# Second and third layer norms in three parts of one column block; the first gate and up chunk block by block

## The diff under test

`PARTS` gives the second and third norms three parts of one block each. The norm of part p is woven into the residuals of part p + 1. The passes over `w_o` and over the last two groups of `w_down` are three, one block each, and each reads all 16 chunks of weights. The first gate and up chunk (f = 0) run block by block; gate 1 is no longer among them. The second norm's last sums over the partitions stand between the first block of gate 0 and that of up 0. The tiles are planned in the new order, and the output is stored in three parts. The function `down_last` and its first call, three chunks of part 0 together, are as before.

```diff
--- before.py
+++ after.py
@@ -32,7 +32,7 @@
 SB_BASE = 16640
 SB_END = 212736
 
-PARTS = (((0, 3),), ((0, 2), (2, 3)), ((0, 2), (2, 3)))
+PARTS = (((0, 3),), ((0, 1), (1, 2), (2, 3)), ((0, 1), (1, 2), (2, 3)))
 TWO_PI_LO = 6.283185
 MAGIC = 12582912.0
 K1 = 144
@@ -376,9 +376,8 @@
             for mo in range(16):
                 for b in range(b0, b1):
                     grid[mo][b] = tiles.new()
-                if p == 1 and mo == 1:
-                    plan_ln(i, 0)
-        plan_ln(i, 1)
+                if p and mo == 1:
+                    plan_ln(i, p - 1)
 
     t_wo = [[None] * 3 for _ in range(16)]
     plan_parts(1, t_wo)
@@ -392,14 +391,14 @@
             t_g[f] = (tiles.new(), tiles.new(), tiles.new(drains=2))
             t_up[f] = [tiles.new() for _ in BLOCKS]
 
-    t_g[0], t_up[0], t_g[1] = [None] * 3, [None] * 3, [None] * 3
-    FIRST = ((t_g[0], "g", 0), (t_up[0], "u", 0), (t_g[1], "g", 1))
-    for b0, b1 in PARTS[1]:
-        for grid, kind, f in FIRST:
-            for b in range(b0, b1):
-                grid[b] = tiles.new(drains=2 if kind == "g" and b == 2 else 1)
-    t_up[1] = [tiles.new() for _ in BLOCKS]
-    plan_gu(range(2, F0[1]))
+
+    t_g[0], t_up[0] = [tiles.new(), None, None], [None] * 3
+    plan_ln(1, 2)
+    t_up[0][0] = tiles.new()
+    t_g[0][1], t_up[0][1] = tiles.new(), tiles.new()
+    t_g[0][2] = tiles.new(tiles.bank[t_ln[1, 2][0][0]], drains=2)
+    t_up[0][2] = tiles.new(tiles.bank[t_ln[1, 2][1][0]])
+    plan_gu(range(1, F0[1]))
     for gi in range(NGRP - 2):
         plan_gu(range(F0[gi + 1], F0[gi + 2]))
         for mo in range(16):
@@ -407,6 +406,7 @@
     plan_gu(range(F0[NGRP - 1], FC))
     t_last = [[None] * 3 for _ in range(16)]
     plan_parts(2, t_last)
+    plan_ln(2, 2)
     before = tiles.before
 
     def bank(t):
@@ -796,22 +796,25 @@
                                         rhs=PB[(i - 3) % 4][:, 1, mt * 128:mt * 128 + n], start=(mt == 0), stop=(mt == 1))
                 ins.then_inc(*fill(t))
         pe.wait_ge(*drained(t_o[NA - 1]))
-        linear("wo", KC, 16, OT, t_wo, blocks=PARTS[1][0])
-        linear("wo", KC, 2, OT, t_wo, blocks=PARTS[1][1])
-        ln_sums(1, 0)
-        linear("wo", KC, 16, OT, t_wo, first=2, blocks=PARTS[1][1])
-        ln_sums(1, 1)
+        for p in range(3):
+            linear("wo", KC, 2, OT, t_wo, blocks=PARTS[1][p])
+            if p:
+                ln_sums(1, p - 1)
+            linear("wo", KC, 16, OT, t_wo, first=2, blocks=PARTS[1][p])
 
 
         pe.wait_ge(*w_ready(("g", 0)))
         pe.wait_ge(*w_ready(("u", 0)))
-        first_chunks = [(w_view[kind, 0][:, :, 128 * f:128 * f + 128], grid) for grid, kind, f in FIRST]
-        first_few(first_chunks, 1, 0)
+        first_chunks = [(w_view[kind, 0][:, :, 0:128], grid) for grid, kind in ((t_g[0], "g"), (t_up[0], "u"))]
+        first_few(first_chunks[0:1], 1, 0)
+        ln_sums(1, 2)
+        first_few(first_chunks[1:2], 1, 0)
         first_few(first_chunks, 1, 1)
+        first_few(first_chunks, 1, 2)
 
         def gate_up(gi):
             for f in range(max(F0[gi], 1), F0[gi + 1]):
-                for kind, grid in (("g", t_g[f]), ("u", t_up[f]))[1 if f == 1 else 0:]:
+                for kind, grid in (("g", t_g[f]), ("u", t_up[f])):
                     W = w_view[kind, f // 2]
                     if f % 2 == 0:
                         pe.wait_ge(*w_ready((kind, f // 2)))
@@ -867,12 +870,13 @@
         down_last((0, 1, 2), 0)
         for mo in range(3, 16):
             down_last((mo,), 0)
-        for mo in range(2):
-            down_last((mo,), 1)
-        ln_sums(2, 0)
-        for mo in range(2, 16):
-            down_last((mo,), 1)
-        ln_sums(2, 1)
+        for p in range(1, 3):
+            for mo in range(2):
+                down_last((mo,), p)
+            ln_sums(2, p - 1)
+            for mo in range(2, 16):
+                down_last((mo,), p)
+        ln_sums(2, 2)
 
 
     def evacuate(eng, is_act, out, src):
@@ -1030,16 +1034,17 @@
         def layer_norm(i, grid):
             for mo in range(16):
                 square(i, 0, grid, mo)
-            square(i, 1, grid, 0)
-            square(i, 1, grid, 1)
-            means(i, 0)
+            for p in range(1, 3):
+                square(i, p, grid, 0)
+                square(i, p, grid, 1)
+                means(i, p - 1)
+                for kc in range(KC):
+                    gains(i, p - 1, kc)
+                    if kc + 2 < 16:
+                        square(i, p, grid, kc + 2)
+            means(i, 2)
             for kc in range(KC):
-                gains(i, 0, kc)
-                if kc + 2 < 16:
-                    square(i, 1, grid, kc + 2)
-            means(i, 1)
-            for kc in range(KC):
-                gains(i, 1, kc)
+                gains(i, 2, kc)
 
         def memory_out(kind, b):
 
@@ -1474,17 +1479,18 @@
 
             for mo in range(16):
                 residual(i, 0, grid, mo)
-            residual(i, 1, grid, 0)
-            residual(i, 1, grid, 1)
-            deviations(i, 0)
+            for p in range(1, 3):
+                residual(i, p, grid, 0)
+                residual(i, p, grid, 1)
+                deviations(i, p - 1)
+                for k in range(0, KC, 2):
+                    normalize(i, p - 1, (k, k + 1))
+                    if k + 2 < 16:
+                        residual(i, p, grid, k + 2)
+                        residual(i, p, grid, k + 3)
+            deviations(i, 2)
             for k in range(0, KC, 2):
-                normalize(i, 0, (k, k + 1))
-                if k + 2 < 16:
-                    residual(i, 1, grid, k + 2)
-                    residual(i, 1, grid, k + 3)
-            deviations(i, 1)
-            for k in range(0, KC, 2):
-                normalize(i, 1, (k, k + 1))
+                normalize(i, 2, (k, k + 1))
 
         for mo in range(16):
             residual(0, 0, t_out, mo)
@@ -1740,14 +1746,13 @@
             load(("sv", q), vs[q])
         for b in range(8):
             load(("wo", b), w_o[b])
-        for mo in range(16):
-            chunk_sum(1, 0, t_wo, mo)
-        for mo in range(16):
-            chunk_sum(1, 1, t_wo, mo)
-            if mo == 2:
-                load(("g", 0), w_gate[0])
-            if mo == 4:
-                load(("u", 0), w_up[0])
+        for p in range(3):
+            for mo in range(16):
+                chunk_sum(1, p, t_wo, mo)
+                if p == 2 and mo == 2:
+                    load(("g", 0), w_gate[0])
+                if p == 2 and mo == 4:
+                    load(("u", 0), w_up[0])
 
         def gate_up(gi):
             for b in range(F0[gi] // 2, F0[gi + 1] // 2):
...
```

More of the change, by code:

```diff
@@ L1767, in pool_program @@
                 load(("d", gi, nb), w_down[gi, nb])
-        for p in range(2):
+        for p in range(3):
             for mo in range(16):
```

## The program it belongs to

```python
def layer_norm(x, g, b):
    xf = x.astype(jnp.float32)
    mu = jnp.mean(xf, axis=-1, keepdims=True)
    var = jnp.mean(jnp.square(xf - mu), axis=-1, keepdims=True)
    y = (xf - mu) * lax.rsqrt(var + LN_EPS) * g.astype(jnp.float32) + b.astype(jnp.float32)
    return y.astype(x.dtype)

def cross_attn(h, k, v, w_q, w_o):
    ...                                     # 4 heads over 256 memory tokens
    return o @ w_o

def conv_ffn(h, buf, w_gate, w_up, conv_w, conv_b, w_down):
    ...                                     # gc: causal convolution of width 3 over h @ w_gate
    out = (jax.nn.silu(gc) * (h @ w_up)) @ w_down
    return out, ext[:, -CONV_BUF:]

    ...
    h = layer_norm(ALPHA * x + mix, ln1_g, ln1_b)
    h = layer_norm(ALPHA * h + cross_attn(h, mk, mv, w_q, w_o), ln2_g, ln2_b)
    f, new_conv = conv_ffn(h, conv_buf, w_gate, w_up, conv_w, conv_b, w_down)
    y = layer_norm(ALPHA * h + f, ln3_g, ln3_b)
```

## The kernel as it stood

| | |
|---|---|
| time before, median of 3 runs | 2216.73 us (2215.84 to 2424.22) |
| the profiled execution | 2216.34 us; span of its slowest core, 7, 2214.8 us |
| spans of the 8 cores | 2201.7 to 2214.8 us |
| TensorE matmul, busy | 1893.9 us, 86% of the span |
| VectorE | 1075.0 us, 49% |
| ScalarE | 616.5 us, 28% |
| GpSimd | 338.1 us, 15% |
| chain that ended last | TensorE 72%, VectorE 11%, DMA 10%, issue 4%, ScalarE 2% |

### One profiled run, no edit

How to read it: one execution, slowest core, us unless ns; L and a number is a source line. 1 busy time by engine, 2 the same in 40 slices (tenths; PEclk the granted TensorE clock), 3 DMA queues, 4 the chain that set the end, 5 groups by cost and what they waited for, 6 DMA issues and landing times.

```text
span 2214.8 us, 36467 instructions; the slowest of 8 cores (2201.7 to 2214.8 us)
## 1 busy us (share of the span) xinstructions
PE 1893.9 (86%) x12844; PEld 1156.7 (52%) x12844; DVE 1075.0 (49%) x2312; ACT 616.5 (28%) x1347; POOL 338.1 (15%) x366
## 2 busy tenths in 40 slices
PE   6998423799979986779958997999999999999991
PEld 2454212466655654446635664666666666666660
DVE  6944988522283045543765435334234244343367
ACT  2122432421143143431343330330231132033134
POOL 2014610013310011114310000000000000001331
PEclk9999666799999987669979998999999999999995
DMA  9612100687797489995213334343452434445504
GB/s 167 103 41 48 39 1 11 178 151 132 127 153 129 74 128 172 169 167 107 39 20 71 64 67 67 57 78 56 79 84 49 70 67 71 82 77 83 103 38 125
DMA packets 57601, 196.16 MB, mean 89 GB/s; under 512 B 6032, under 2 KB 13072, under 8 KB 56784
## 3 DMA queue, kind: packets, MB, share of 16 engines
q0 software_dynamic: 44704, 165.64, 45.9%
q1 hardware_dynamic: 12720, 28.19, 4.2%
HBM read 343.81 MB, written 15.49 MB: 162 GB/s over the span
## 4 chain that ended last, share of the span: by engine, by line
PE 72%; DVE 11%; DMA 10%; issue 4%; ACT 2%; POOL 0%; DVEq 0%; ACTq 0%; POOLq 0%
PE psb L822 29%; PE psb L696 16%; PE psb L838 8%; PE psb L857 5%; PE psb L521 5%; DMA wx<-kTs 5%; DVE RT L1142 3%; DVE TS L1142 2%; PE psb L715 2%; DMA ws<-vs 1%; PE psb L550 1%; PE psb L551 1%; DMA ws<-w_q 1%; DMA XPRE<-xp 1%; PE psb L745 1%
## 5 line engine op out<-in xcount | busy, mean ns | idle before, releaser
L822 PE MATMUL psb<-AT,ws 128*128 128x364 bf16 (+1 forms) x4080 | 638.7, 318 | 9.1 <-ACT GE L1100 9.1
L822 PEld LDWEIGHTS psb<-AT,ws 128*128 128x128 bf16 x4080 | 398.3, 98 | 248.9 <-issue 11.3
L1142 DVE TENSOR_TENSOR RT<-RT,psb 128x364 f32<-128x364 f32 (+1 forms) x288 | 138.5, 528 | 219.7 <-PE psb L838 118.0
L838 PE MATMUL psb<-ACTG,ws 128*128 128x364 bf16 (+1 forms) x1344 | 216.0, 321 | 18.8 <-DVE RT L1142 10.7
L838 PEld LDWEIGHTS psb<-ACTG,ws 128*128 128x128 bf16 x1344 | 131.8, 99 | 102.3 <-issue 25.2
L696 PE MATMUL psb<-AT,ws 128*128 128x364 bf16 (+1 forms) x1056 | 166.4, 319 | 1.7 <-DMA ws<-w_o 1.1
L1543 DVE CAST UE<-psb 128x364 bf16<-128x364 f32 x88 | 43.1, 531 | 250.4 <-PE psb L822 250.4
L1523 DVE SCALAR_TENSOR_TENSOR CA<-GE,CW,CA 128x128 f32<-128x128 f32 (+3 forms) x264 | 135.9, 570 | 52.3 <-ACT CA L1120 47.7
L1611 POOL TENSOR_TENSOR LNT<-LNT,RT 128x728 f32<-128x728 f32 (+2 forms) x70 | 123.9, 1769 | 193.7 <-DVE RT L1142 153.8
L696 PEld LDWEIGHTS psb<-AT,ws 128*128 128x128 bf16 x1056 | 103.1, 98 | 64.6 <-issue 4.2
L1006 ACT ACTIVATE LNT<-RT 128x728 f32<-128x728 f32 (+2 forms) x80 | 59.9, 749 | 275.5 <-DVE LNT L1142 215.8
(11 more groups left out here) (252 smaller groups left out, 2577.1 us busy)
## 6 DMA issues: line engine op xcount, KB each, us to landing
ws<-w_gate POOLq DMA_DIRECT2D x22, 1024.0 KB, 9.7
ws<-w_up POOLq DMA_DIRECT2D x22, 1024.0 KB, 9.8
ws<-w_down POOLq DMA_DIRECT2D x32, 512.0 KB, 6.5
ws<-kTs POOLq DMA_DIRECT2D x10, 1024.0 KB, 27.9
ws<-vs POOLq DMA_DIRECT2D x10, 1024.0 KB, 25.6
RT<-xr SPq DMA_DIRECT2D x4, 2180.0 KB, 21.9
ws<-w_out POOLq DMA_DIRECT2D x8, 1024.0 KB, 11.5
ws<-w_k POOLq DMA_DIRECT2D x8, 1024.0 KB, 14.2
```

What stands on the lines that cost most here:

```text
L822: ins = pe.matmul(out=bank(t)[:, 0:c1 - c0], lhsT=W[:, kc, (f % 2) * 128:(f % 2) * 128 + 128], rhs=AT[:, kc, c0:c1], start=(kc == 0), stop ...
L838: ins = pe.matmul(out=bank(t)[:, 0:c1 - c0], lhsT=W[:, fl, (mo % 2) * 128:(mo % 2) * 128 + 128], rhs=ACTG[gi % 2][:, fl, c0:c1], start=(fl ...
L1142: tt = lambda out, a, b, op: dve.tensor_tensor(out=out, in0=a, in1=b, op=op)
```

## Measured

Run time went down by 0.74%.

| | before | after |
|---|---|---|
| time, median of 26 runs each | 2220.81 us | 2200.58 us |
| ratio | | 0.9926, interval 0.9908 to 0.9944 |

A forecast was written before the change was run, and what follows sets the result against it. Both regions were taken to end on VectorE while TensorE has work. From 2216.7 us, 10 us for the third norm and 15 us for the second were subtracted, giving 2192 us, range 2180 to 2207.

The forecast's parts named there:

- within 2%: Whole kernel: measured time within 2% of the time before, chance 0.92; faster by over 2% 0.05, slower 0.03.
- VectorE would keep within about 3 us of TensorE in the last part, so 13 of 16 us come back: Last part before both norms: VectorE normalizes half as much beside each part, so 13 of the 16 us lag return.
- The three first chunks over one block hide 3.7 us instead of 7.3, about 3 us lost: Third norm, start of last w_down pass: gated product comes some 7 us after last up chunk; about 3 us lost.
- The first pass over `w_o` would wait about 9 us: Second norm: first pass takes 40 us instead of 79, a block each 5 us; blocks land at best 6.2 us apart.
- The second norm would bring 15 us: Second norm through first feed-forward chunks: the point where TensorE went on at 1170.9 is reached near 1156, gain 15 us.
- The 11: After the first feed-forward chunks: TensorE, before held by banks until 1170.9, goes on near 1156; part of the 15 us.
- The 4: Second norm: last residual ends near 1121 instead of 1125.1, last output 25.3 us behind it; part of the 15 us.
- The chain behind the last residual stays as it is: After the last residual: the last part keeps its 362 columns, so the chain there stays.
- It would end not faster if weights paced the first passes of both matrices and the clock fell: w_o and w_down: another 10 us of w_down waits and 15 us at lower clock eat both gains, 2218 us; no chance given.

The follow-up runs named there:

- run 153: Not a follow-up run: "run" is a verb here, matmuls of 364 columns run 153 to 155 ns apart.

## Looking back

### Why the prediction was right, and where it was not

The main cause of the measured gain (0.74%, ratio 0.9926; medians 2220.8 and 2200.6 us) is the order of the first feed-forward chunks. Before, the second gate chunk (gate 1) was computed part by part together with the first gate and up chunks; ScalarE copies its banks out only after the whole elementwise work of the first chunk, and the next up chunk reuses them, so TensorE stood 9.1 us. With only that changed, both norms as before, TensorE waited 0.3 us there, the kernel took 2206.7 us against 2218.9 (ratio 0.9946, interval 0.9931 to 0.9961), and the way from the start of the pass over `w_o` to the first product through `w_down` was 10.4 us shorter. The third norm in three parts, alone, gave the rest: 2210.0 us, ratio 0.9966 (0.9953 to 0.9979). Both ratios together make 0.9912, within the interval of the whole change (0.9908 to 0.9944). The second norm in three parts gave nothing: its last sums start 141.7 us behind the start of the pass over `w_o`, 141.5 before.

The prediction was 2192 us, 25 us faster; the range of 2180 to 2207 held the measured time, and "within 2%" was right. It expected 9 us too much, step by step:

- **VectorE would keep within about 3 us of TensorE in the last part, so 13 of 16 us come back.** This step failed, in size. In the third norm 10.2 us came back (from the start of the last 14 chunks to the sums: 52.0 us before, 41.9 after), and VectorE's last residual ended 6.1 us behind the last matmul. The prediction halved what is normalized and took the catching up for granted. Halving the columns took a pair of chunks on VectorE from 6.13 to 4.62 us against TensorE's 4.95, so it gains 0.33 us a pair, and it enters the part 7.7 us late, held by the deviation of the part before.
- **The three first chunks over one block hide 3.7 us instead of 7.3, about 3 us lost.** The mechanism was right, the term mis-sized. The gated product came 8.0 us after the last up chunk, not 7, and the wait was 4.3 us. The matmuls behind it ran 0.172 us each over 104 of them instead of 0.154, another 1.8 us: the granted clock was 0.68 from 2035 to 2040 us on core 7. Against this stands a wait of 1.3 us for banks ahead of these chunks, which went. With six chunks ahead of the wait for the product instead of three, nothing else changed, the stage from the first chunk to the norm's last sums took 129.3 us instead of 135.5, and the kernel 2194.8 us (ratio to before 0.9893).
- **The first pass over `w_o` would wait about 9 us.** Right in mechanism and near in size: 8.2 us of waits for weights on the mean of four cores, 7.1 of them behind the first matmul, and on core 7 some 2.4 us of slower matmuls between them. Its blocks of 1 MB come some 6 to 7 us apart (TensorE starts on one at 999.8, 1006.7, 1012.6 and 1019.0 us), and it would use one each 5 us. The Trainium skill's page "DMA: Bandwidth & Descriptors", section "Measured (HBM→SBUF, 128 partitions, SWDGE, issued from GpSimd)", gives a core some 358 GB/s of reads when both cores of a memory domain stream. The trace agrees: the loads read float32 and write 167 to 172 GB/s of bf16 in the slices ahead of the pass, thus about 340 GB/s read.
- **The second norm would bring 15 us: 4 by an earlier last output, the other 11 because TensorE no longer stands before banks once it is done with the first chunks.** The 11 were 10, and they need no third part at all: they came in full with two parts. The 4 were 0, by the same missed catching up: VectorE's last residual ended 6.9 us behind the last matmul instead of 3 (1123.1 and 1116.2 us on core 7), and what that gained over the kernel before went into the waits for weights and the slower matmuls. With six of the eight weight blocks of `w_o` left out, the sums came 9.8 us earlier and the kernel took 2189.4 us (ratio to before 0.9867). So the parts do gain there, and the weights take it.
- **The chain behind the last residual stays as it is.** Nearly: from the third norm's last sums to the last output it is 24.9 us on every core before and 23.2 after, 1.7 us less. Most of it is seen: the pair of the middle part that VectorE normalizes just ahead of the last deviation has 364 columns and takes 1.87 us, with 728 it was 3.38. From the sums to the end of the kernel it is 31.3 and 27.8 us; the rest is the landing of the last stores, which varies by core and execution (3.8 to 10.1 us on the cores of the kernel before), and no run shows it to be the change's work. With only the order of the chunks changed, the last output still comes 24.9 us behind the sums, yet the end 28.9 behind them.
- **It would end not faster if weights paced the first passes of both matrices and the clock fell.** Half of this came: the pass over `w_o` waited and its matmuls slowed. The last pass over `w_down` did not wait for weights even when it had no other wait, with six chunks ahead of the gated product.

Undisturbed matmuls of 364 columns run 153 to 155 ns apart, at a granted clock of 1.00, the 2.4 GHz level. The Trainium skill's page "TensorE: Matmul & The Clock Gate", section "Back-to-back issue gap", has a formula for an isolated matmul at that clock, which gives 154 ns for 364 columns; for a stream of many columns it expects less, 131 ns at 512. The trace agrees with the formula and not with the lower figure: these are streams, and in the kernel before 384 matmuls of 512 columns were busy for 83.0 us, 216 ns each.

### What to carry to other kernels

When work is cut into more parts to hide a tail, every part passes over all the weights, and the first part, being shorter, needs them sooner: compare the time of one part's pass per weight block with the time in which a block lands, in the first part, and count what other waits a short first group used to hide. An engine that works beside another closes a gap only by the difference of their periods times the number of rounds; whether that is enough is a division to be made. And a chunk begun early holds its banks until its consumer gets to it in order; begin only as many as can be copied out at once.

### What was not expected of the hardware

Halving the columns of VectorE's float32 normalizing does not halve its time in the norm. Where nothing disturbs them, an operation of 728 columns follows the last one after 0.83 us and one of 364 after 0.45: 0.38 us saved for each 364 columns, 0.07 us that stays. But four in a row take 3.94 us from their start to the next operation's, and 2.43 after, where 3.31 and 1.80 would do. The first of each four runs beside GpSimd's add of the chunk sums (1.04 us) and lasts 1.54 us instead of 0.92, and 1.17 instead of 0.54 after: 0.63 us lost in every pair, whatever the columns. The Trainium skill's page "VectorE: DVE Perf Modes", section "The TRN2 errata — SBUF-src ops pay a fixed extra latency per instruction", names a fixed part per instruction beside one column a cycle at 0.96 GHz; 364 columns are 0.379 us by that rate, and the trace agrees. Its advice of 512 elements and more per operation stands against parts of 364.

A wait of 4.29 us cost TensorE 1.8 us more than itself: the granted clock fell from full speed, 2.4 GHz, towards the 1.2 GHz level (mean 0.68 over the 5 us that hold the end of the wait), and the 104 matmuls behind it took 17.87 us. With the wait gone the clock read 1.00 from 2033 to 2050 us.
